# Up projection of three blocks by one Strassen level on 256-token halves, with the squares and sums of u on GpSimd

**Profiler page.** The page is one execution under the profiler, slowest core; times in us unless marked ns, Lnnn a source line. Parts: engine busy times, 40 slices in busy tenths (PEclk is TensorE's granted clock), DMA queues, the critical chain, the costliest instruction groups (busy, mean ns, idle before and its releaser), DMA issues.

```text
span 2527.2 us, 31134 instructions
## 1 busy us (share of the span) xinstructions
PE 2490.0 (99%) x11724; PEld 2087.1 (83%) x11724; DVE 1691.7 (67%) x2473; ACT 1247.7 (49%) x1832; POOL 345.9 (14%) x328
## 2 busy tenths in 40 slices
PE   8999999999999999999999999999999999999998
PEld 7888887888788888888888888888888888888887
DVE  5677467566767786665566778656665687765566
ACT  5544354544554455455455445545455445554344
POOL 0034200000304320000110431000020143000000
PEclk9999999999999999999999999999999999999999
DMA  8522458555732143544442215354444213443443
GB/s 292 183 84 67 157 194 304 182 205 171 261 134 67 51 175 117 190 144 133 166 168 82 67 56 203 100 183 150 150 167 147 70 59 107 160 134 120 164 150 133
DMA packets 201681, 369.48 MB, mean 146 GB/s; under 512 B 8032, under 2 KB 120032, under 8 KB 192576
## 3 DMA queue, kind: packets, MB, share of 16 engines
q1 hardware_dynamic: 200912, 367.25, 43.0%
q10 hardware_dynamic: 624, 0.27, 0.0%
HBM read 336.03 MB, written 31.46 MB: 145 GB/s over the span
## 4 chain that ended last, share of the span: by engine, by line
PE 86%; DVE 5%; DMA 3%; ACT 2%; issue 2%; POOL 1%; DVEq 0%; SPq 0%; ACTq 0%; POOLq 0%
PE banks L2174 25%; PE banks L2175 25%; PE banks L2176 25%; PE banks L2348 3%; POOL queries L946 1%; PE banks L2387 1%; PE banks L2391 1%; PE banks L2327 1%; DVE w_lo L1527 1%; PE banks L2372 1%; PE banks L2304 1%; DMA xres<-in_x 1%; DMA raw<-w_out_mix 1%; DVE xres L1928 0%; DVE query_dec L1679 0%
## 5 line engine op out<-in xcount | busy, mean ns | idle before, releaser
L2174 PE MATMUL banks<-h_hi,w_hi 128*128 128x512 f32 (+1 forms) x1728 | 666.5, 386 | 3.3 <-issue 1.3
L2176 PE MATMUL banks<-h_hi,w_lo 128*128 128x512 f32 (+1 forms) x1728 | 659.0, 381 | 0.0
L2175 PE MATMUL banks<-h_lo,w_hi 128*128 128x512 f32 (+1 forms) x1728 | 659.0, 381 | 0.0
L1527 DVE TENSOR_TENSOR w_lo<-raw,w_hi 128x1024 fp32r<-128x1024 f32 x284 | 357.6, 1294 | 105.2 <-ACT w_hi L1030 97.6
L1520 DVE TENSOR_TENSOR w_lo<-raw,w_hi 128x2048 fp32r<-128x2048 f32 x122 | 292.6, 2398 | 149.2 <-ACT w_hi L1023 145.4
L1030 ACT ACTIVATE w_hi<-raw 128x1024 fp32r<-128x1024 f32 x248 | 253.9, 1053 | 279.3 <-PE banks L2174 93.0
L2174 PEld LDWEIGHTS banks<-h_hi,w_hi 128*128 128x128 f32 x1728 | 324.9, 188 | 66.2 <-issue 4.8
L2176 PEld LDWEIGHTS banks<-h_hi,w_lo 128*128 128x128 f32 x1728 | 324.8, 188 | 63.3
L2175 PEld LDWEIGHTS banks<-h_lo,w_hi 128*128 128x128 f32 x1728 | 325.0, 188 | 60.9
L2174 PE MATMUL banks<-w_hi,u_hi 128*128 128x512 f32 x896 | 350.9, 392 | 2.3 <-DVE w_lo L1527 1.8
L2176 PE MATMUL banks<-w_hi,u_lo 128*128 128x512 f32 x896 | 349.4, 390 | 0.0
(11 more groups left out here) (237 smaller groups left out, 3485.7 us busy)
## 6 DMA issues: line engine op xcount, KB each, us to landing
raw<-in_w_up SPq DMA_DIRECT2D x64, 1024.0 KB, 5.7
raw<-w_mix SPq DMA_DIRECT2D x64, 1024.0 KB, 4.7
raw<-in_gla_w_in SPq DMA_DIRECT2D x56, 1024.0 KB, 5.1
raw<-in_w_down SPq DMA_DIRECT2D x48, 1024.0 KB, 5.1
raw<-w_out_mix SPq DMA_DIRECT2D x24, 512.0 KB, 4.3
raw<-in_w_out SPq DMA_DIRECT2D x21, 512.0 KB, 3.7
xin<-in_w_down SPq DMA_DIRECT2D x10, 1024.0 KB, 5.1
w_mix<-xin SPq DMA_DIRECT2D x10, 1024.0 KB, 5.3
```

Source lines behind the costliest of these rows:

```text
L1527: nc.vector.tensor_tensor(w_lo[:, i % 2, at], raw[:, i % 2, at], w_hi[:, i % 2, at].bitcast(F32), ALU.subtract).then_inc(lo_split.sem, 1)
L2174: after_chunk(pe.matmul(to, left[0], right[0], start=start, stop=False, skip_group_check=goes_on))
L2175: pe.matmul(to, left[0], right[1], start=False, stop=False, skip_group_check=goes_on)
L2176: return pe.matmul(to, left[1], right[0], start=False, stop=stop, skip_group_check=goes_on)
```

**Timings so far.**

| | before |
|---|---|
| median of 3 runs (lowest to highest) | 2530.14 us (2529.99 to 2530.43) |
| span of the profiled execution | 2527.2 us |
| TensorE matmul busy | 2490.0 us (99%), 11724 instructions |
| VectorE busy | 1691.7 us (67%) |
| ScalarE busy | 1247.7 us (49%) |
| GpSimd busy | 345.9 us (14%) |
| granted TensorE clock, mean | 0.999 |
| share of TensorE in the chain that ended last | 86% |

**Reference program.**

```python
def sq_relu_mlp(h, w_up, w_down):
    u = jax.nn.relu(h @ w_up)          # (2048, 1024) @ (1024, 4096)
    return (u * u) @ w_down            # (2048, 4096) @ (4096, 1024)
...
        x = x + jnp.concatenate([y_mix, y_mem.astype(y_mix.dtype)], axis=-1) @ w_out[i]
        x = x + sq_relu_mlp(rms_norm(x, norm_mlp[i]), w_up[i], w_down[i])
    return rms_norm(x, final_norm)
```

**Patch.** In blocks 1 to 3 the up chunks 2 to 15 are each computed as seven products (M1 to M7) of 128 hidden columns by 256 tokens over 512 of the 1024 features: 84 matmuls with 256 moving columns in the place of 48 with 512. The three products that share a corner of the result accumulate in one PSUM bank, and between them ScalarE copies what the other corner needs into `c_parts` and VectorE adds to it. Four sums of h (S1 to S4) are made and split once per block, S1 and S2 on VectorE, S3 and S4 on GpSimd. The four weight sums of each chunk are made once, in block 0, on GpSimd, and stored to DRAM (`w_up_mix`). The weights of a chunk come in two loads, "up a" and "up b". Squares and sums of u in these chunks are made by GpSimd (`late_squares`). The order in blocks 1 to 3 becomes four up chunks and then the seven down products of their group, and every group begins as the last one did before, with the products of the fourth u chunk deferred (`group_start`). The rows of x for the next block's norm come one by one.

```diff
+PLAIN_UPS = 2
+LATE_UPS = UPS - PLAIN_UPS
+LATE_RING = DEPTH
+
+LATE_UP_A = (("M1", A11, 0), ("M2", A12, 1), ("M6", S2, 2), ("M5", S1, 3))
+LATE_UP_B = (("M7", S3, 1), ("M3", S4, 0), ("M4", A22, 2))
+LATE_MLP = []
+for _g in range(GROUPS):
+    for _c in range(DEPTH * _g, DEPTH * (_g + 1)):
+        LATE_MLP += [("up", _c)] if _c < PLAIN_UPS else [("up a", _c), ("up b", _c)]
+    LATE_MLP += [("down", _g, j) for j in range(len(PRODUCTS))]
+LATE_LAST_UP = LATE_MLP.index(("up b", UPS - 1))
...
+def late_bank(c, name):
+
+    return {"M2": 6, "M5": 1, "M3": 1}.get(name, 7 if c % 2 else 0)
...
+                def up_mix(s, c):
+
+                    i = FIRST.mlp + s
+                    w = as_kblocks(raw, i % 2, KD)
+                    b11, b12, b21, b22 = (w[:, KG * r:KG * (r + 1), P * f:P * (f + 1)] for r in range(2) for f in range(2))
+                    t2, t1, t3, t4 = (e[:, j, :].rearrange("p (k c) -> p k c", k=KG)
+                                      for e in (up_mix_t2_t1, up_mix_t3_t4) for j in range(2))
+                    pool.wait_ge(*raw_loaded[i % 2].at(n, i // 2))
+                    if c > PLAIN_UPS:
+                        pool.wait_ge(up_mix_stored, 32 * (c - PLAIN_UPS))
+                    pool_link(nc.gpsimd.tensor_tensor(t1, b12, b11, ALU.subtract))
+                    pool_link(nc.gpsimd.tensor_tensor(t2, b22, t1, ALU.subtract))
+                    nc.gpsimd.tensor_tensor(t3, b22, b12, ALU.subtract)
+                    nc.gpsimd.tensor_tensor(t4, b21, t2, ALU.subtract).then_inc(up_mix_made, 1)
+
+                def h_sums():
+
+                    pool.wait_ge(*read(n, ("hT", 1, KD // 2 - 1)))
+                    pool.wait_ge(*read(n, ("hT", 0, KD // 2 - 1)))
+                    a11_hi, a11_lo = (e[:, 0:KG, early_h].bitcast(F32) for e in (h_hi, h_lo))
+                    a21_hi, a21_lo = (e[:, 0:KG, late_h].bitcast(F32) for e in (h_hi, h_lo))
+                    a12_hi, a12_lo = (e[:, KG:KD, early_h].bitcast(F32) for e in (h_hi, h_lo))
+                    nc.gpsimd.tensor_tensor(s3_sum[:], a11_hi, a21_hi, ALU.subtract)
+                    pool_link(nc.gpsimd.tensor_tensor(s3_part[:], a11_lo, a21_lo, ALU.subtract))
+                    nc.gpsimd.tensor_tensor(s3_sum[:], s3_sum[:], s3_part[:], ALU.add).then_inc(s34_sum_ready.sem, 1)
+                    pool.wait_ge(*s12_sum_ready.at(n, 1))
+                    pool_link(nc.gpsimd.tensor_tensor(s4_sum, a12_hi, s2_sum[:], ALU.subtract))
+                    nc.gpsimd.tensor_tensor(s4_sum, s4_sum, a12_lo, ALU.add).then_inc(s34_sum_ready.sem, 1)
+
+                def late_squares(c):
+
+                    a1, b1, b2, a2, s1, s2, s3, s4 = (u_parts[:, e, :] for e in range(8))
+                    k = c - PLAIN_UPS
+                    pool.wait_ge(*relu_ready.at(n, k))
+                    nc.gpsimd.tensor_tensor(u_parts[:, 0:3, :], u_parts[:, 0:3, :], u_parts[:, 0:3, :], ALU.mult)\
+                        .then_inc(body_ready.sem, 1)
+                    pool.wait_ge(*read(n, ("up", c, "M4")))
+                    pool_link(nc.gpsimd.tensor_tensor(u_parts[:, 3, :], u_parts[:, 3, :], u_parts[:, 3, :], ALU.mult))
+                    pool.wait_ge(*body_ready.at(n, k))
+                    pool_link(nc.gpsimd.tensor_tensor(s1, a2, b2, ALU.add))
+                    nc.gpsimd.tensor_tensor(s3, a1, a2, ALU.subtract)
+                    pool_link(nc.gpsimd.tensor_tensor(s2, s1, a1, ALU.subtract))
+                    nc.gpsimd.tensor_tensor(s4, b1, s2, ALU.subtract).then_inc(sums_ready.sem, 1)
...
+                def s_high(e):
+
+                    if e == S4:
+                        act.wait_ge(*weights_used.at(n, last_piece(c_mlp + PLAIN_UPS - 1)))
+                    act.wait_ge(*(s34_sum_ready if e in (S3, S4) else s12_sum_ready).at(n, int(e in (S2, S4))))
+                    total = {S1: s1_sum[:], S2: s2_sum[:], S3: s3_sum[:], S4: s4_sum}[e]
+                    nc.scalar.activation(up_operand[e][0], total, ACT.Copy).then_inc(s_hi_ready.sem, 1)
+
+                def keep_part(c, name):
+
+                    e = {"M1": 0, "M6": 1, "M5": 2}[name]
+                    if c > PLAIN_UPS:
+                        act.wait_ge(*relu_ready.at(n, c - 1 - PLAIN_UPS))
+                    act.wait_ge(*full(n, ("up", c, name)))
+                    nc.scalar.activation(c_parts[:, e, :], bank(("up", c, name))[:, 0:HALF], ACT.Copy)\
+                        .then_inc(bank_read[bank_of(("up", c, name))], 1)
+
+                def late_relu(c):
+
+                    for name in ("M2", "M7", "M3"):
+                        act.wait_ge(*read(n, ("up", c, name)))
+                    act.wait_ge(*u_ready.at(n, 2 * c - 1))
+                    nc.scalar.activation(u_parts[:, 0:3, :], c_parts[:], ACT.Relu).then_inc(relu_ready.sem, 1)
+
+                def corner(c):
+
+                    act.wait_ge(*full(n, ("up", c, "M4")))
+                    act.wait_ge(*u_ready.at(n, 2 * c - 1))
+                    nc.scalar.activation(u_parts[:, 3, :], bank(("up", c, "M4"))[:, 0:HALF], ACT.Relu)\
+                        .then_inc(bank_read[bank_of(("up", c, "M4"))], 1)
...
+                def late_up(s, c):
+
+                    ahead = c - 1 if c % DEPTH else None
+                    after = s + 2
+                    if c == PLAIN_UPS:
+                        relu_square(1, 1)
+                    elif ahead is not None:
+                        corner(ahead)
+                    late_split_hi(s + 1, 0)
+                    if c == PLAIN_UPS:
+                        s_high(S4)
+                    keep_part(c, "M1")
+                    late_split_hi(s + 1, 1)
+                    keep_part(c, "M6")
+                    if ahead is not None:
+                        u_high(ahead, False)
+                    late_split_hi(after, 0)
+                    keep_part(c, "M5")
+                    late_split_hi(after, 1)
+                    if ahead is not None:
+                        u_high(ahead, True)
+                    late_relu(c)
+
+                def late_down(s, g, j):
+
+                    c, more = DEPTH * g + DEPTH - 1, s + 1 < len(LATE_MLP)
+                    if j == 0:
+                        corner(c)
+                        late_split_hi(s + 1, 0)
+                        late_split_hi(s + 1, 1)
+                        u_high(c, False)
+                        late_split_hi(s + 2, 0)
+                        u_high(c, True)
...
+                def late_mlp():
+                    split_hi(n, c_mlp + 1)
+                    relu_square(0, 0)
+                    relu_square(0, 1)
+                    late_split_hi(2, 0)
+                    late_split_hi(2, 1)
+                    finish_u(0)
+                    for e in (S1, S3, S2):
+                        s_high(e)
+                    relu_square(1, 0)
+                    for s, what in enumerate(LATE_MLP):
...
+                def h_sums():
+
+                    for half in range(2):
+                        dve.wait_ge(*read(n, ("hT", half, KD // 2 - 1)))
+                    a11_hi, a11_lo = (e[:, 0:KG, early_h].bitcast(F32) for e in (h_hi, h_lo))
+                    a21_hi, a21_lo = (e[:, 0:KG, late_h].bitcast(F32) for e in (h_hi, h_lo))
+                    a22_hi, a22_lo = (e[:, KG:KD, late_h].bitcast(F32) for e in (h_hi, h_lo))
+                    nc.vector.tensor_tensor(s1_sum[:], a21_hi, a22_hi, ALU.add)
+                    link(nc.vector.tensor_tensor(s1_part[:], a21_lo, a22_lo, ALU.add))
+                    nc.vector.tensor_tensor(s1_sum[:], s1_sum[:], s1_part[:], ALU.add).then_inc(s12_sum_ready.sem, 1)
+                    dve.wait_ge(*s12_sum_ready.at(n, 0))
+                    link(nc.vector.tensor_tensor(s2_sum[:], s1_sum[:], a11_hi, ALU.subtract))
+                    nc.vector.tensor_tensor(s2_sum[:], s2_sum[:], a11_lo, ALU.subtract).then_inc(s12_sum_ready.sem, 1)
...
+                def add_part(c, name):
+
+                    e, kept = {"M2": (0, "M1"), "M7": (2, "M5"), "M3": (1, "M6")}[name]
+                    dve.wait_ge(*full(n, ("up", c, name)))
+                    dve.wait_ge(*read(n, ("up", c, kept)))
+                    nc.vector.tensor_tensor(c_parts[:, e, :], bank(("up", c, name))[:, 0:HALF], c_parts[:, e, :], ALU.add)\
+                        .then_inc(bank_read[bank_of(("up", c, name))], 1)
+
+                def late_up(s, c):
+
+                    ahead = c - 1 if c % DEPTH else None
+                    if s and LATE_MLP[s - 1][0] == "down":
+                        add_down(*LATE_MLP[s - 1][1:])
+                    late_split_lo(s + 1, 0)
+                    if c == PLAIN_UPS:
+                        u_sums(1)
+                        s_low(S2)
+                    add_part(c, "M2")
+                    late_split_lo(s + 1, 1)
+                    if c == PLAIN_UPS:
+                        s_low(S4)
+                    if ahead is not None:
+                        u_low(ahead, False)
```

(101 more changed lines are left out.)

406 lines of the change are left out of this document (328 added, 78 removed).

**Forecast.** TensorE, at its own matmul pace, was taken to bound the MLP of every block. From 2530.1 us, less 33.6 gained, plus 12 for loop stalls and 6 for the sums of h, came 2515 us, between 2499 and 2550.

**Effect.** The edit cost 5.6% of the run time.

The changed kernel takes 2671.26 us (median of 4 runs, 2668.29 to 2674.29) against 2530.13 us before: 1.0555 times as long, with a 95% interval of 1.054 to 1.0569, or 141 us more. The forecast was 2515 us, between 2499 and 2550.

A forecast was written before the change was run, and what follows sets the result against it.

The forecast's parts named there:

- The pace of the matmuls: Late up chunks: 0.12 us per 256-column matmul, so 84 take 10.08 us against 10.88 for a plain chunk, 0.80 us less.
- a bound, 33.6 us: Late up chunks: the most the shorter TensorE work could gain over 14 chunks in 3 blocks, 33.6 us.
- The loop through GpSimd: Late up chunks, chunk to chunk: about 11 us, stalling each of 12 groups 0.5 to 1.5 us, some 12 us.
- two paces of GpSimd: GpSimd's squares and sums in late up chunks: 512 columns taken at 1.29 us in one stretch, 2.08 us in another.
- The two bounds of the loop: Late up chunks: estimated 10 us at GpSimd's first pace, 12.5 us at its second, against 10.08 us of TensorE.
- The sums of h stall each block for 2 us: MLP of each late block: about 12 us of VectorE work ahead of the first product needing them; 6 us in all.
- The strongest way to the other side: Late up chunks: GpSimd at 2.08 us per 512 columns throughout, loop 12.5 us, kernel about 2590 us; any slower result 0.20.

**Why the prediction was wrong.**

The forecast was 2515 us, a gain; measured were 2671.3 us, a loss of 141. The main cause is the squares and sums of u on GpSimd, which in the late blocks come too late for what waits for them: with that work cut to 16 of 256 columns the kernel took 2597.8 us, 73.5 us less, where the prediction had priced them at 12 us. In the trace they stand in a loop from chunk to chunk of 11.87 us, against 10.08 us of TensorE's work. The sums of h at the start of each MLP come second: without them and their splits the kernel took 2630.0 us, 41 us less, against 6 us in the prediction. The diagonals of the next norm come third: built four chunks earlier, 9.5 us less. With all three places taken away it took 2538.5 us, within 0.3% of the kernel before.

The cuts at 2630.0 and 2661.7 us rest on one run each, and a stretch that no cut touches, up to the MLP of block 1, took 6 to 7 us more in them than in the changed kernel. Behind that stretch the three cuts won 76.7, 45.1 and 13.8 us, 135.6 in sum, and together 135.5: the three losses add up. The kernel before was 122.0 us shorter there than the changed one, so with the three places gone the late blocks gain 13.5 us.

Point by point:

- *The pace of the matmuls: 0.12 us for 256 columns, 0.227 us for 512, so a Strassen chunk of 84 takes 10.08 us against 10.88.* The pace held, 0.12 us apart wherever TensorE was not waiting, and with it the small gain: not 12.5% of a chunk but 7%. Taken as a bound, 33.6 us, it was right. It was not collected: even with GpSimd's work cut away the later chunks of a group came every 10.74 us, since ScalarE waits 2.27 us in each for VectorE (low part of the sums, add of M3) before it can do the next ReLU, and behind that ReLU stand a weight split and the copy of M1 that TensorE needs. With all three places taken away the late blocks gained 13.5 us together.
- *The loop through GpSimd takes about 11 us and costs about 1 us a group, 12 us in all.* This step failed by its size: 12 us forecast, 73.5 us measured. The loop took 11.87 us, of which GpSimd's six steps took 8.1 us. I had read two paces of GpSimd in the trace (1.29 and 2.08 us for 512 columns) and took a middle between them. But 2.08 us is the mean of instructions of 1.29 to 2.38 us and no pace of its own; a step of the loop took long (1.6 us for 256 columns, against 0.75) when VectorE was already at work on two operands in SBUF as it began, and here VectorE splits weights most of the time. The two bounds of the loop, 10 and 12.5 us, do not fit each other either: 2048 columns at the two paces differ by 3.2 us, not 2.5. I had also priced the stall of one place in a group where TensorE waits in several: the third and fourth chunk, the corner add before M4 in each, the first down weights, and 2.7 us for the sums of the fourth chunk.
- *The sums of h stall each block for 2 us.* This step failed most clearly: TensorE waited 9.9 us and then 2.1 to 2.7 us more in each of three blocks, and 6 us forecast stand against 41 measured. I counted the work of VectorE alone, at its undisturbed pace. The trace has instructions of 1.22 us that took 3.42 beside GpSimd, and the wait went by program order, from the sums of h to the sums of u of chunk 0 to the ReLU of chunk 1, which I had not followed.
- *Nothing said of the diagonals.* Missed: they were put behind GpSimd's squares of the last chunk, and a matmul early in the last group waited 8.1 us for them in blocks 1 and 2.
- *Nothing said of block 0.* Missed: the stretch from the start to the MLP of block 1 grew by 17.3 us, and by 23 to 24.5 us in the five kernels that leave block 0 as the change has it. GpSimd's weight sums read `raw`, and the queue that reloads it waits for them and for their stores; in the trace GpSimd's sum ended at 397.3 us, the load behind it landed at 407.2, and TensorE went on at 409.6 after a wait of 5.6 us. No run isolated this, and the stretch varied by 3.6 us even where its instructions were those of the kernel before.
- *Nothing said of the clock.* Missed: the mean granted clock was 0.982 against 0.999 before, half clock for some 96 us of the span. After 9.9 us without work the matmuls of 256 columns started 0.213 us apart, not 0.12, for the first of them. So such a stall costs more than it lasts. By the Trainium skill, page "TensorE: Matmul & The Clock Gate", part 1, the array's clock is gated to half rate when it is idle and let through in full by activity; the trace agrees, with levels of 0.50 and 1.00 and nothing between. How much of the 141 us is the clock's was not isolated; 48 us bounds it.
- *The strongest way to the other side: GpSimd slow all through, about 2590 us.* That was the right mechanism with too small a price, since it had no part for the diagonals, block 0 and the clock, and 2 us a block for the start of the MLP. Its own terms (2.4 us in 30 chunks and at 12 starts of a group, on top of the rest) add up to nearer 2600 than 2590.

That VectorE and GpSimd stretch each other is the reading that ties the first two causes. With all ten sums of h on VectorE they took 12.0 us in a row at 1.22 us each, and the kernel 2661.9 us, 9.3 us less than with half of them on GpSimd: the second engine was no help but a loss. How much of the 73.5 us is this stretch and how much GpSimd's own pace was not isolated. By the Trainium skill, page "SBUF — State Buffer", section "Who interferes with whom", VectorE and GpSimd share a pair of ports as an exclusive lock, held for a whole instruction, and a VectorE instruction with at most one input in SBUF, outside its two-port modes, stays out of it. The trace is in line with that: a sum of 256 columns on GpSimd took 0.75 us at one time and 1.6 at another, while VectorE's adds that read one operand from PSUM kept their 0.41 to 0.43 us throughout.

Is it GpSimd's own slowness, or only the Strassen loop around it? Both. With plain up chunks and GpSimd doing the same squares and sums the kernel took 2568.6 us, 37 us more than before. There the loop had room, and still ScalarE stood 3.76 us waiting for the sums with the splits of the next weights behind it, so that TensorE waited some 2 us at most starts of the down products (nine of twelve in blocks 1 to 3).

**What to carry to other kernels.**

Before an arithmetic saving on TensorE is counted, take the pace of the smaller matmul from the trace, and then write down the longest loop from chunk to chunk through all engines; if its length with contended durations exceeds TensorE's part, the saving is not collected, and a stall can cost more than it lasts through the clock: here matmuls went at half pace behind one of 9.9 us and, for 3.4 us, behind one of 2.7. Work moved from VectorE or ScalarE to GpSimd is to be priced at the duration that GpSimd shows beside a busy VectorE, and VectorE's own instructions at theirs beside a busy GpSimd. Whatever an in-order engine waits for holds up all that stands behind it, so follow each new wait to the next split or bank that TensorE needs.

**What the runs showed of the hardware that was not expected.**

- A fixed part of some 0.013 us in each fp32r matmul at full clock: 0.120 us for 256 columns, 0.227 us for 512. At half clock 256 columns took 0.213 us, which is 256 columns at 1.2 GHz with nothing added.
- A square on GpSimd, both operands the same tensor, is quicker than an operation on two: for 512 columns 1.04 us (squares of u in the kernel with plain up chunks) against 1.27 to 1.30 us with two different operands where nothing disturbed them.
- Beside GpSimd, VectorE's instructions stretched up to 2.8 times (1.22 to 3.42 us), and 5.9 times for a short one beside a long one (0.42 to 2.46 us). GpSimd's stretched too, from 2.40 to 4.45 us for 1024 columns.
